# An encoder layer: output projection, cross-attention and FFN norm as one pipeline, memory work and decay preparation moved ahead of window attention

## The edit

The phases become norm_a, rope_t, proj, mem, attn, conv, dnp, dn, mid and ffn.

- `mem` is new, between proj and attn. It holds the decay preparation (before in dnp), the memory norm, and the k and v projections. Their inputs and the first half of w_ckv are requested at proj.
- dnp keeps only POOL's clearing of buffers. The table transfers (Ltab, Rtab) go out at attn, ahead of the sink's transfer.
- `mid` replaces oproj, norm_b, cproj's q part, cross, co and norm_d. It has 32 beats with no phase boundary: in beat g, tile g goes through the output projection, tile g-1 through its post-norm, add and pre-norm, unit g-6 (a head by 512 tokens) through the q projection, unit g-9 through softmax and the value product, tile g-13 through the second projection and its norms, and tile g-15 through the last transposes. The softmax now has tokens on partitions with a row maximum, a sum from the exponential, and transposes of the probabilities. Where only one of the two projections runs, it alternates between two PSUM bank pairs.
- In dn the buffers Dx, D2 and eg become single, kqg has 3 instead of 4, the second exponential of a unit moves from step 1 to step 5, and w_out is requested at step 6 of the last unit.

```diff
-            begin(pe, "dnp")
-            pe.wait_ge(dp_v, 10)
...
+            begin(pe, "mem")
+            pe_norm(pe, "c", 2, norm_c_mem)
+            pe.wait_ge(dp_v, 10)
...
+            for q4 in range(2):
+                pe.wait_ge(d_wm0 if q4 == 0 else d_wm1, 32)
+                for mt in range(2):
+                    pe.wait_ge(kv_a, k - 7)
...
+            pe.wait_ge(dp_v, 19)
...
+        def pair_o(t):
+            return 2 if t % 2 and t < 7 else 0
+        def pair_c(t):
+            return 0 if t % 2 and t >= 5 else 1
...
+        def pe_mid(pe):
...
+            for g in range(MB):
+                if on(g, 13):
+                    c_ = g - 13
+                    if c_ == 0:
+                        pe.wait_ge(d_wco, 32)
+                    pe.wait_ge(m_oc, 4 * (c_ // 4) + 4)
+                    if c_ >= 5:
+                        pe.wait_ge(m_s2, c_ - 1)
+                        pe.wait_ge(m_s1, 16)
+                    elif c_:
+                        pe.wait_ge(m_s2, c_)
+                    for c in range(8):
+                        for hf in range(2):
+                            ins = pe.matmul(out=bank(2 * pair_c(c_) + hf), lhsT=mixT[:, c, TS[c_]], rhs=wco[:, c, CS[hf]], start=c == 0, stop=c == 7)
+                    ins.then_inc(m_c, 1)
+                if on(g, 15): ...   # 8 transposes of the FFN norm's tile
+                if on(g, 6): ...    # q projection, first half
+                if on(g, 9): ...    # 8 transposes of the probabilities, after m_pn
+                if on(g, 6): ...    # q projection, second half, after m_qa
+                if on(g, 9): ...    # value product, after the probabilities' copy
+                if on(g, 0):
+                    if g == 0:
+                        pe.wait_ge(d_wo, 48)
+                    elif 2 <= g < 7:
+                        pe.wait_ge(m_s1, g - 1)
+                    elif g >= 7:
+                        pe.wait_ge(m_s1, g)
+                    ...             # 16 matmuls of the output projection
+                if on(g, 8): ...    # scores, after m_oc of the unit before
+                if on(g, 2): ...    # 8 transposes of the pre-norm's tile
...
+        def act_rms(act, src, col, s_, n):
+            act.activation(out=mjunk, in_=src, func=AF.Square, accum_out=small[:, col:col + 1]).then_inc(s_, 1)
+            act.wait_ge(s_, 3 * n + 1)
+            act.activation(out=small[:, col + 1:col + 2], in_=small[:, col:col + 1], func=AF.Ln, scale=1.0 / D, bias=EPS).then_inc(s_, 1)
+            act.wait_ge(s_, 3 * n + 2)
+            act.activation(out=small[:, col + 1:col + 2], in_=small[:, col + 1:col + 2], func=AF.Exp, scale=-0.5).then_inc(s_, 1)
+        def act_mid(act):
+            for g in range(MB):
+                if on(g, 1):
+                    t = g - 1
+                    act.wait_ge(m_o, t + 1)
+                    act_rms(act, pbig[pair_o(t)][:], 2 * (t % 4), m_a1, t)
+                if on(g, 9): ...    # four exponentials of 128x256, with sums
+                if on(g, 13): ...   # act_rms on the second projection (m_a2)
+                if on(g, 6): ...    # copy of the first q half (m_qa)
+                if on(g, 1):
+                    t = g - 1
+                    act.wait_ge(m_x1, t + 1)
+                    act_rms(act, x1[:, t, :], 8 + 2 * (t % 4), m_n1, t)
+                if on(g, 9): ...    # copy of the value product, 128x1024 (m_oc)
+                if on(g, 13): ...   # act_rms on the new x1, after m_x2 (m_n2)
...
+        def dve_mid(dve):
+            for g in range(MB):
+                if on(g, 3): ...    # evacuate transposes, tile g-3
+                if on(g, 9): ...    # row maximum, 128x1024
+                if on(g, 1):
+                    t = g - 1
+                    dve.wait_ge(m_a1, 3 * t + 3)
+                    if t:
+                        dve.wait_ge(m_x1, t)
+                    scaled(etmp, pbig[pair_o(t)][:], 2 * (t % 4), gbc).then_inc(m_s1, 1)
+                if on(g, 9): ...    # reciprocal, four scalings of 128x256
+                if on(g, 15): ...   # evacuate transposes, tile g-15
+                if on(g, 13): ...   # scaled() of the second projection (m_s2)
+                if on(g, 9): ...    # evacuate the probabilities' transposes
+                if on(g, 6): ...    # copy of the second q half (m_qv)
+                if on(g, 1): ...    # scaled() of x1 into hb1 (m_h1)
+                if on(g, 13): ...   # scaled() of x1 into hb2 (m_h2)
...
+            begin(pool, "mid")
+            for g in range(MB):
+                if on(g, 1):
+                    t = g - 1
+                    pool.wait_ge(d_r[t % 4], 16 * (t // 4 + 1))
+                    pool.wait_ge(m_s1, t + 1)
+                    pool.tensor_tensor(out=x1[:, t, :], in0=etmp, in1=x1[:, t, :], op=ALU.add).then_inc(m_x1, 1)
+                if on(g, 13): ...   # the same with etmp2, m_s2, m_x2
...
+            elif n == NU - 1 and r == 6:
+                pool.wait_ge(e_gm, NU)
+                pool.wait_ge(e_kq, NU)
+                ...                 # the three transfers of w_out into wo
...
             begin(sp, "attn")
             sp.wait_ge(dp_a, 6)
             ...                     # scr out, Rtab and Ltab back
+            sp.dma_start(out=gbc, in_=gains["g_mix_post"].partition_broadcast(128)).then_inc(d_gbc, 16)
+            sp.dma_start(out=sk_f, in_=sink_d).then_inc(d_snk, 16)
```

More of the change, by code:

```diff
@@ L71, in view @@
             n *= s
+        off, nb = off + at, nb - at
         assert n * esz <= nb
@@ L187, in build_program @@
         gdnb = A.alloc("gdnb", [128, 128], F32, top=True)
-        A.release("cosT", "sinT", "ropeA0", "ropeA1", "ropeB0", "ropeB1")
-        attn_oT = A.alloc("attn_oT", [128, 4, S_LEN], BF16, top=True)
+        kcT = A.alloc("kcT", [128, 8, 256], BF16, top=True)
+        vc = A.alloc("vc", [128, 2, D], BF16, top=True)
+        xm = [A.alloc("xm%d" % i, [128, D], F32) for i in range(2)]
+        memT = A.alloc("memT", [128, 8, 256], BF16)
+        wsm = [A.alloc("wsm%d" % i, [128, 8, 512], BF16) for i in range(2)]
+        norm_c_mem = alloc_norm("c")
+        alb = A.alloc("alb", [128, 8], F32)
+        dtb = A.alloc("dtb", [128, 8], F32)
+        spx = A.alloc("spx", [128, NT, 16], F32)
+        spa = A.alloc("spa", [128, NT, 16], F32)
+        g_ = A.alloc("g_", [128, NT, 8], F32)
+        g3 = A.alloc("g3", [128, 3, NT, 8], BF16)
+        gr = A.alloc("gr", [128, NT, 8], F32)
+        gx = A.alloc("gx", [128, 2, 8, NT], F32)
+        gy = A.alloc("gy", [128, 2, 8, NT], F32)
+        gxs = A.alloc("gxs", [128, 3, 2, 128], BF16)
+        gTs = A.alloc("gTs", [128, 6, 128], BF16, top=True)
+        gtot = A.alloc("gtot", [128, 8, NT], F32)
+        A.release("ab")
+        kgs = A.alloc("kgs", [128, 8, NT], F32, top=True)
+        gl = A.alloc("gl", [128, 8, NT], F32, top=True)
+        Ltab = A.alloc("Ltab", [108, 32, 128], BF16, top=True)
+        Rtab = A.alloc("Rtab", [108, 512], BF16, top=True)
+        A.release("g_", "g3", "gr", "gx", "gy", "gxs", "gtot", "spx", "spa", "alb", "dtb")
+        free_norm("c")
+        A.release("xm0", "xm1", "memT", "wsm0", "wsm1", "cosT", "sinT", "ropeA0", "ropeA1", "ropeB0", "ropeB1")
+        mixT = A.alloc("mixT", [128, 8, S_LEN], BF16, top=True)
+        attn_oT, dn_oT = mixT[:, 0:4, :], mixT[:, 4:8, :]
         sk_f = A.alloc("sk_f", [1, 8], F32)
@@ L221, in build_program @@
[L221 to L229, removed]
@@ L230, in build_program @@
-        eg = [A.alloc("eg%d" % i, [128, 512], F32) for i in range(2)]
+        A.release("hT", "xbp0", "xbp1", "dwb0", "dwb1", "rtmp0", "rtmp1", "wsl0", "wsl1")
+        Dx = A.alloc("Dx0", [128, 512], F32)
+        D2 = A.alloc("D20", [128, 512], F32)
+        eg = A.alloc("eg0", [128, 512], F32)
         qkb = [A.alloc("qkb%d" % i, [128, 4, 128], BF16) for i in range(4)]
         Mb = [A.alloc("Mb%d" % i, [128, 4, 128], BF16) for i in range(2)]
-        kqg = [A.alloc("kqg%d" % i, [128, 4, 2, 128], BF16) for i in range(4)]
+        kqg = [A.alloc("kqg%d" % i, [128, 4, 2, 128], BF16) for i in range(3)]
@@ L252, in build_program @@
-        NE = 4
+        wcq = A.view("kqT", [128, 8, D], BF16, at=16384)
+        wco = A.alloc("wco", [128, 8, D], BF16, top=True)
         x1 = A.alloc("x1", [128, NT, D], F32)
[L254 to L279, removed]
+        etmp = A.alloc("etmp", [128, D], F32)
@@ new lines, in build_program @@
+        gcpre, gcpost, gfpre = (A.alloc("g%d" % i, [128, D], F32, top=True) for i in range(3))
+        etmp2 = A.alloc("etmp2", [128, D], F32, top=True)
+        hb1 = [A.alloc("hb1%d" % i, [128, D], BF16) for i in range(2)]
+        hb2 = [A.alloc("hb2%d" % i, [128, D], BF16) for i in range(2)]
+        mjunk = A.alloc("mjunk", [128, D], BF16)
+        qcb = [A.alloc("qcb%d" % i, [128, 2, 512], BF16) for i in range(4)]
+        Pb = [A.alloc("Pb%d" % i, [128, 4, 256], BF16) for i in range(2)]
@@ L280, in build_program @@
```

(118 more changed lines are left out.)

633 lines of the change are left out of this document (293 added, 340 removed).

## The computation

```python
def reference(x, mem, positions, ...):
    h = _rms_norm(x, g_mix_pre)
    aq, ak, av, dqkv, dgate, dalpha, dbeta = jnp.split(h @ w_in, IN_SPLITS, axis=-1)
    attn_o = _window_attention(rope(aq), rope(ak), av, attn_sink)     # +-128 tokens, 8 heads
    dn_o = _gated_deltanet(dqkv, dgate, dalpha, dbeta, ...)           # conv, decay, chunked delta rule, 2 directions
    mix = jnp.concatenate([attn_o, dn_o], axis=-1) @ w_out            # 1024 x 1024
    x = x + _rms_norm(mix, g_mix_post)
    # 4 heads of 256, 256 memory tokens
    hq = _rms_norm(x, g_cross_pre) @ w_cq
    k, v = jnp.split(_rms_norm(mem, g_mem) @ w_ckv, 2, axis=-1)
    p = jax.nn.softmax(jnp.einsum('bqhd,bkhd->bhqk', hq, k) * 256 ** -0.5, axis=-1)
    c = jnp.einsum('bhqk,bkhd->bqhd', p, v) @ w_co
    x = x + _rms_norm(c, g_cross_post)
    f = _swiglu(_rms_norm(x, g_ffn_pre), w_gate_up, w_down)           # width 2816
    return x + _rms_norm(f, g_ffn_post)
```

## Where the time went without the edit

| | |
|---|---|
| time, median of 3 (lowest to highest) | 1765.11 us (1761.45 to 1767.96) |
| profiled execution: its time / its span | 1765.93 us / 1764.4 us |
| spans of the 8 cores | 1751.9 to 1764.4 us |
| mean granted clock of the cores | 0.879 to 0.883 |
| PE / DVE / ACT / POOL busy, share of span | 75% / 31% / 39% / 31% |
| last matmul of conv's stage (window 600 to 610), first delta-rule matmul with the table (L827) | before 610 us, 637.1 us |
| last delta-rule transpose (L908) starts | 890.7 us |
| output projection (L669) starts | 913.0 us |
| k projection (L570) starts, q projection (L587) starts and last starts | 1026.2, 1058.0, 1115.5 us |
| FFN gate/up (L654) starts | 1271.4 us |
| end of the span | 1764.4 us |

### Its profile

One profiled execution on the slowest core, in us unless ns is written; L12 is line 12 of the kernel. 1 busy time (PEld: TensorE's weight loads), 2 busy tenths in 40 slices (PEclk: granted clock), 3 DMA queues, 4 the chain that ended last, 5 costly groups with the idle time before them and its releaser, 6 DMA issues.

```text
span 1764.4 us, 24347 instructions; the slowest of 8 cores (1751.9 to 1764.4 us)
## 1 busy us (share of the span) xinstructions
PE 1325.5 (75%) x8195; PEld 674.7 (38%) x8195; DVE 548.6 (31%) x904; ACT 685.5 (39%) x1280; POOL 542.3 (31%) x433
## 2 busy tenths in 40 slices
PE   1248767678657659988739349887599999799997
PEld 1123331123223338876614224333344444344443
DVE  2453110001110148888714611343512111111111
ACT  3310035546655439988713611543511111111111
POOL 0013245543221238899816100035000012100012
PEclk9999785569787869999969579999599999899999
DMA  7300230000100000000044360353144411344301
GB/s 168 126 0 7 37 48 0 1 1 8 17 1 0 1 10 3 2 2 3 2 108 143 61 116 16 48 91 65 36 72 74 82 31 53 73 82 73 60 36 60
DMA packets 37812, 80.25 MB, mean 45 GB/s; under 512 B 5018, under 2 KB 20646, under 8 KB 37566
## 3 DMA queue, kind: packets, MB, share of 16 engines
q0 software_dynamic: 26928, 46.44, 16.7%
q1 hardware_dynamic: 10766, 32.27, 5.5%
HBM read 116.54 MB, written 8.59 MB: 71 GB/s over the span
## 4 chain that ended last, share of the span: by engine, by line
PE 59%; ACT 11%; DMA 9%; issue 7%; POOL 6%; DVE 6%; SPq 0%; ACTq 0%; POOLq 0%; DVEq 0%
PE pb L654 17%; PE pb L669 15%; PE pb L462 4%; PE pb L731 4%; PE pb L587 3%; PE pb L741 3%; DMA arena<-x 2%; ACT arena L360 2%; PE pb L475 2%; ACT arena L951 2%; PE pb L851 2%; DMA arena<-w_gu 2%; DVE arena L380 1%; DMA arena<-w_out 1%; POOL arena L1499 1%
## 5 line engine op out<-in xcount | busy, mean ns | idle before, releaser
L654 PE MATMUL pb<-arena 128*128 128x512 bf16 x1408 | 309.7, 383 | 23.9 <-DMA arena<-w_gu 23.7
L669 PE MATMUL pb<-arena 128*128 128x512 bf16 x1216 | 268.1, 384 | 28.2 <-DMA arena<-w_out 21.9
L654 PEld LDWEIGHTS pb<-arena 128*128 128x128 bf16 x1408 | 138.1, 99 | 195.2 <-issue 34.4
L669 PEld LDWEIGHTS pb<-arena 128*128 128x128 bf16 x1216 | 119.8, 99 | 176.2 <-issue 36.6
L424 POOL TENSOR_TENSOR arena<-arena 128x1024 f32<-128x1024 f32 x48 | 112.6, 2347 | 227.1 <-DVE arena L420 227.1
L1312 DVE TENSOR_TENSOR arena<-pb,arena 128x512 bf16<-128x512 f32 x88 | 56.8, 686 | 277.1 <-ACT arena L1038 276.9
L1038 ACT ACTIVATE arena<-pb 128x512 bf16<-128x512 f32 x88 | 47.8, 594 | 244.9 <-PE pb L654 244.8
L395 PE MATMUL pb<-arena 128*128 128x128 bf16 x400 | 50.6, 306 | 117.7 <-DVE arena L380 117.7
L410 ACT ACTIVATE arena<-pb 128x1024 f32<-128x1024 f32 x48 | 49.2, 1024 | 227.6 <-PE pb L669 227.6
L1108 ACT CAST arena<-pb 128x512 bf16<-128x512 f32 x224 | 124.4, 602 | 15.5 <-PE pb L855 12.0
L1482 POOL DMA_DIRECT2D arena<-w_gu x44 | 23.4, 532 | 313.3 <-PE pb L654 277.6
(11 more groups left out here) (197 smaller groups left out, 2125.2 us busy)
## 6 DMA issues: line engine op xcount, KB each, us to landing
arena<-w_gu POOLq DMA_DIRECT2D x44, 512.0 KB, 5.5
arena<-x SPq DMA_DIRECT2D x32, 512.0 KB, 3.6
out<-arena SPq DMA_DIRECT2D x16, 512.0 KB, 2.6
arena<-w_inr POOLq DMA_DIRECT2D x6, 1024.0 KB, 15.0
arena<-w_dn POOLq DMA_DIRECT2D x3, 1536.0 KB, 25.4
arena<-w_ckv POOLq DMA_DIRECT2D x4, 1024.0 KB, 11.8
arena<-w_cq POOLq DMA_DIRECT2D x2, 1024.0 KB, 10.2
arena<-w_co POOLq DMA_DIRECT2D x2, 1024.0 KB, 12.1
```

The source lines that it names most:

```text
L654: ins = pe.matmul(out=bank(B + 2 * a_ + nn), lhsT=w_[:, c, a_, :], rhs=h3T[:, c, CS[tg * 2 + nn]], start=c == 0, stop=c == 7)
L669: ins = pe.matmul(out=p2[:, CS[hf]], lhsT=lhs(c), rhs=w_[:, c, CS[hf]], start=c == 0, stop=c == nk - 1)
```

## Measured

About level: a run takes 0.43% more time than it did.

| | before | changed |
|---|---|---|
| time, median of 14 (lowest to highest) | 1766.28 us (1761.45 to 1773.1) | 1773.01 us (1768.65 to 1783.85) |
| ratio, 95% interval | | 1.0043 (1.0025 to 1.0061) |
| span of the profiled execution | 1764.4 us | 1771.5 us |

The forecast was 1728 us with a range of 1695 to 1765. Laid side by side, the two traces say where the 7.1 us between the spans come from. The boundaries are the first or last matmul of each line on TensorE.

A forecast was written before the change was run, and what follows sets the result against it. Output projection to FFN norm was taken as bound by serial phases, the pipeline's beats by serial chains. -46 (mid 312) -24 -18 +45 +10 = -33, about 4 more off for gate/up: 1728 us, range 1695 to 1765.

The forecast's parts named there:

- The wait for the output projection's weights (w_out): At the output projection, TensorE's 21.9 us wait for w_out was to shrink by about 18 us.
- The decay idle ahead of the delta rule: At decay preparation, idle was to fall from 33 to about 9 us, 24 less; 7 us of clearing stays.
- The memory part: Ahead of attention: 10 us of serial small VectorE steps, memory norm, k and v projection with weight wait, near 45 us.
- The transfer of the attention sink's 8 numbers: Ahead of attention: the sink transfer, now behind the tables, was to delay attention by about 10 us.
- Light beats: In mid: one tile through ScalarE, VectorE, GpSimd, ScalarE takes about 8 us with handovers; some 10 beats, 80 us.
- Full beats: In mid: the three full beats were to take about 14.5 us each, some 44 us.
- Beats with attention: In mid: about 12 us each, 16 of them, some 190; scores, exponential, transposes, value product share banks and wait.
- Mid takes 312 us: Output projection to FFN norm: near 305 to 320 us instead of 358, without the memory part; -46 in the sum.
- The four parts of the estimate: Mid's length: light beats 80 us, attention beats some 190, full beats some 44, the ends about 5.
- the gate/up load: At the FFN: the earlier gate/up load was to take about 4 us more off.
- The delta rule: In dn: single-buffered units lose 0.3 us each, counted only in the case for a slower kernel.
- The strongest way to the other side: In mid: low clock, in-order engines stalling each other, 14 us a beat, mid 400 or more; slower by over 0.5%: 0.09.

## Review

### Why the prediction was wrong: mid's beats, and the order in front of attention

**The main cause.** The change replaced the phases from output projection to FFN norm by one pipeline (mid), cut into beats in which each engine takes one step of every tile in flight, and this pipeline is not shorter than the phases. Without the memory part, which the change moved elsewhere, the phases took 319.5 us; the pipeline takes 340.8, with no engine busy for more than 242 of them. Most beats are as long as a chain through three in-order engines, in which steps of different tiles stand behind each other. This was shown by running the same instructions in another order: with the norms one beat later, transposes and value product one beat behind the exponential, and the row maximum first on VectorE, mid took 297.6 us and the kernel 1730.01 us (0.9796 of before, 0.9778 to 0.9815), against 1.0043 for the change as made. Of the 43 us that mid got shorter, 31 came out of the stretch of the beats with attention's work. The work in mid was not less: VectorE's busy time was 19 us more, and TensorE's, the part that a higher clock shortens, fell by only 6 to 9 us.

**Step by step.**

- *The wait for the output projection's weights (w_out) shrinks by about 18 us.* Right in kind and size: 22.4 to 1.6 us, 20.8 saved.
- *The decay idle ahead of the delta rule falls from 33 to 9 us.* Nearly right: 21.2 us saved over the stretch, and 9.0 us of waiting for GpSimd's clearing remain.
- *The memory part costs near 45 us ahead of attention.* Right: 43.0 us, from 241.8 to 284.8 us, with the part of the decay preparation that moved there.
- *The transfer of the attention sink's 8 numbers, now behind the decay tables, costs about 10 us.* Right in kind, too small: TensorE's wait ahead of attention went from 10.1 to 26.7 us, and with the transfer moved to the front it was 7.6 and the span 20.2 us shorter. The forecast gave no parts for its 10 us. In the trace the sink is requested 17 us after the first of the transfers ahead of it (286.7 to 303.8 us), and in 7.8 of these the copies to scratch, from which the tables are read back, land.
- *Light beats, with the output projection alone, take 8 us by the chain of ScalarE, VectorE, GpSimd, ScalarE.* Right for those behind the first three: 7.6 us. With the second sum of squares one beat later they took 4.8.
- *Full beats, with both projections and attention, take 14.5 us.* Right: 14.6.
- *Beats with attention take 12 us, 16 of them 190 us.* **This is the step that failed.** The beats from the first q matmul to the last value product, without the three full ones, took 93 us ahead of the full beats and 119 behind them, 212 us together. The first three, which have no softmax yet, took 9.1 us each; the four with the output projection and attention 16.6; the six with the second projection 13.1; the three with no q left 13.3. The forecast gave as the reason that scores, exponential, transposes and value product wait for each other. That is so, but a beat holds more than this. In the four of 16.6 us some 8 us go from the scores to the probabilities' transposes, and then the second q half, the value product and another tile's output projection, some 9 us together, stand on TensorE in front of the next scores. In the beats with the second projection the row maximum waits on VectorE behind the scaling of another tile, which waits for ScalarE's sum of squares, which stands behind the copy of the value product. With the order changed as told above the two kinds took 12.0 and 11.6 us.
- *Mid takes 312 us.* It took 340.8. The four parts of the estimate came to 319 us (80, 190, 44 and 5), and the attention beats' 22 us make 341; the light beats and the ends, 85 us in the estimate, took 67 in beats and 17 in the last two tiles' transposes, which wait 7.0 and 6.5 us with nothing else in flight. Another 4 us for the gate/up load were taken off a second time, since that wait (9.2 us ahead of the first gate/up matmul) was already inside the 358 us of before; the FFN itself got no shorter (493.1 and 495.3 us). So of the 44 us between the forecast difference (-37) and the difference of the spans (+7), some 33 are mid's; the rest is in the main the sink's transfer, 6.6 us over its 10, and the delta rule's 5.8 us.
- *The delta rule was left out of the sum,* and stood in the way to the other side at 0.3 us a unit. Its loop grew by 5.8 us. With the buffers and the order of that part alone in the kernel before, the loop grew by 3.9 us and the time by 0.13% (0.01% to 0.25%). That time is smaller than the loop's growth, and the other 2 us of the loop were not settled.
- *The strongest way to the other side (1800 us)* named the right mechanism, engines that stall each other, at far too large a size (mid 400 us). A mid of 341 took back 33 of the 37 us that were expected, and the sink and the delta rule the rest.

**Where the expected gain went,** then: 38.8 us of memory work moved out of the stretch and came back in front of attention, serial there too; the decay preparation's 21 us came back there as some 4 us in the new stage (its 43.0 us less the 38.8) and as the 16.6 us by which the sink's transfer, behind the tables, held up attention; and the pipeline gave back 21 us of what the vanished w_out wait had saved. With the new order in mid and the sink's transfer at the front, the same design took 1712.4 us, 0.9697 (0.9674 to 0.972) of before.

Cutting one link of the chains gave little: the norms a beat later took 7 us off mid, the transposes and value product a beat later 4 us. Both cuts together with the new order took 43. How much of that is the order's and how much the two cuts' together was not tried.

### What to carry to other kernels

A software pipeline over in-order engines is priced by walking each engine's program through one beat, with all steps of all tiles in it, not by following one tile's data: a step is as late as whatever stands before it in its engine's queue and its PSUM bank. Put the step that restarts the longest loop (here the row maximum) first on its engine and give each hand-over between engines a beat of its own (here both were tried together, not one by one). Judge a single cut with care, since the chain closes over the next link: 7 and 4 us alone, 43 with the rest. Put a tiny transfer that opens a stage ahead of the others on its queue; here that was worth 1.2% in the changed kernel (20.2 us of the span) and 1.0% on top of the new order (17.6 us).

### What the runs showed of the hardware that was not expected

The new order of mid brought a cost that the order of the change had hidden: VectorE and GpSimd hold each other up. The scaling of a normalised tile reads two fp32 operands from SBUF. In mid of the changed kernel it took 1.31 us on average, in the reordered one 1.92, while the same operation reading one operand from PSUM stayed at 1.28. That makes the 19 us that VectorE's busy time grew. Groups of the changed kernel, then of the reordered one (line, shapes, count, busy us, mean ns, idle before):

```profile
L1331 DVE SCALAR_TENSOR_TENSOR arena<-arena 128x1024 bf16<-128x1024 f32 x32 | 41.7, 1305 | 80.4 <-ACT arena L1043 80.4
L1331 DVE SCALAR_TENSOR_TENSOR arena<-pb,arena 128x1024 f32<-128x1024 f32 x32 | 40.9, 1277 | 12.1 <-ACT arena L1043 12.1
```

```profile
L1336 DVE SCALAR_TENSOR_TENSOR arena<-arena 128x1024 bf16<-128x1024 f32 x32 | 61.3, 1920 | 3.6 <-ACT arena L1048 3.6
L1336 DVE SCALAR_TENSOR_TENSOR arena<-pb,arena 128x1024 f32<-128x1024 f32 x32 | 40.9, 1277 | 22.6 <-ACT arena L1048 17.0 <-POOL arena L1545 4.9 <-POOL arena L1549 0.7
```

In the kernel with only the norms one beat later, one such scaling began 0.39 us after GpSimd's add of 2.35 us and took 3.04 us, which is about the rest of the add and its own 1.28; another began 0.22 us ahead of an add, took 1.27 us, and the add took 3.25:

```profile
947.87 3.04 DVE L1331 SCALAR_TENSOR_TENSOR arena<-arena 128x1024 bf16<-128x1024 f32 x1 [0.54 <-ACT arena L1043]
...
952.03 1.27 DVE L1331 SCALAR_TENSOR_TENSOR arena<-arena 128x1024 bf16<-128x1024 f32 x1
```

```profile
947.48 2.35 POOL L1540 TENSOR_TENSOR arena<-arena 128x1024 f32<-128x1024 f32 x1 [1.54 <-DVE arena L1331]
952.25 3.25 POOL L1540 TENSOR_TENSOR arena<-arena 128x1024 f32<-128x1024 f32 x1 [2.42 <-DVE arena L1331]
```

In both pairs the one that started first ran at full speed and the other waited for it. The Trainium skill, page "SBUF — State Buffer", section "SBUF: two separate sides", says the same: the port pair that the two engines share is "an **exclusive lock**, not a bandwidth split", among others between a VectorE operation with two SBUF inputs and a GpSimd operation that reads SBUF. The trace agrees, with 1.27 us for the one that is first and 3.04 us for the one that comes second.

Waits once a beat also go with a lower clock of TensorE. In the four beats of 16.6 us of the changed kernel the second q half (8 matmuls) follows a wait of 3.6 to 5 us and the transposes, and takes 3.0 to 3.6 us; in the full beats, where that wait is 1.4 us, it takes 1.9. The granted clock is 0.84 of full speed from 1010 to 1073 us, a mean over stretches at 2.4 and at 1.2 GHz, and 1.00, all at 2.4 GHz, in the full beats (1073 to 1117 us).
